# A two-layer hybrid attention step: compression pages before value pages, and a softmax and sums moved between products

## The chip, the cores and the metric

The kernel runs on one core of a Trainium2 chip. TensorE (PE in the profile) multiplies matrices, ScalarE (ACT) applies functions, VectorE (DVE) works elementwise and reduces, GpSimd (POOL) works elementwise and also requests loads, SyncE (SP) only requests loads and stores, and 16 DMA engines move the data. Each engine runs its own instructions in order and waits on semaphores for the others. The metric is the device time of one execution in microseconds (us), the median of several.

## The reference

One inference step for 256 prompt tokens and 8 samples of 4 new tokens, each sample with 1024 past tokens in paged caches. Only layer 0's attention and layer 1's compression of the cache matter here:

```
# layer 0: heads 0-7 stick-breaking, heads 8-15 block-sparse (MoBA), over past + new keys
z = q . k * scale ; w = exp(log_sigmoid(z) + log_gap)             # stick-breaking weights
gate = q . mean(k of a block of 256) ; keep the best 3 of 4 blocks ; p = softmax(kept scores)
o = w . v  and  p . v
# layer 1: keys and values of the cache compressed, independent of layer 0
blocks = 32 tokens, stride 16, of the paged k_cmp or v_cmp, plus a position term
k_cmp, v_cmp = silu(blocks @ w1) @ w2
...
h = h + o @ w_out ; h = h + swiglu(rms_norm(h))                   # both layers
```

Everything is float32.

## The kernel before

Layer 0's decode attention first walks the key cache: 16 chunks (`k0`), each a 2 MB load that TensorE transposes and multiplies with the queries (`decode_k0`). The eight samples are two groups of four; chunks 0 to 7 give the scores of group 0, chunks 8 to 15 those of group 1. The softmax of a group is `sigmoids0` and `exp0` on ScalarE, `scores0` (copies of the block-sparse scores), `blocks0` (block selection and maximum), `sticks0` (the stick-breaking scan) and `soft0` on VectorE. Group 0's lies among the last key chunks, group 1's right after them.

Then comes a list of `steps` (lines 286 to 317), which the engines walk alike. The value cache of layer 0 is read in 16 steps V0 to V15 (2 MB each, four requests of SP; a sample pair's heads are picked after every fourth). Layer 1's compression of the cache, which needs nothing of layer 0, is woven into them: eight pairs cmp0 to cmp7 (two samples each, keys first, then values), each 16 pages of 128 KB, eight requested by SP and eight by GpSimd (line 2139). In this text T(k,g) is the transpose step g of pair k (`("turned", k, g)`, eight of them, `turn_cmp`), evicted by ScalarE and VectorE half each (`keep_cmp`, line 1826); P(i) is product i of 64, eight to a pair, done in two halves (line 899). Products need sums of the transposed pages: `sum_chunks` on VectorE for the first sample of a pair (line 1841, for pairs 0 and 4 also 1844), `sum_second` on GpSimd for the other (line 2097). T(k+1,0) to T(k+1,7) stand between the first products of pair k: T(1,0) ahead of P1, T(2,0) ahead of P8, T(3,0) ahead of P16, T(4,0) ahead of P24. `second` is the second layer of the compression, two products later than its input. Turned weights of group 1 (`turn_weights0`) stand at products 20 to 25. V_AFTER says after which product a value step stands.

All these loads go through one ring of three slots (`plan`, lines 313 to 330 and 358 to 392): the loads stand in the order of their steps, load n goes to slot n mod 3 and is requested when the load three before it has been used. SP requests in the order of the plan; GpSimd requests its pages pair by pair, and after those of pair k does the four sums of pair k - 1. TensorE takes a pair only when all 16 of its pages are there:

```
if name in landed_half:
    eng.wait_ge(s_half[s], landed_half[name])
...
if 8 * kp + g == 1:          # turn_cmp: the bank of T(0,1) held the new tokens' scores
    pe.wait_ge(r_ps[0], 6)
    pe.wait_ge(r_sg, 6)
```

`r_ps` counts VectorE's reads of the scores, `r_sg` ScalarE's.

Of the kernel before, what the change touches and what calls it, by code (L numbers as in the profile page):

```python
# [22 lines left out]
TS = NB * NQ  # L23
# [81 lines left out]
def trunk(nc, off, x_prompt, x_sample, cache_kv0, cache_kv1, state_win, page_table, w_in0, w_out0, w_in1, w_out1,  # L105
# [3 lines left out]
    with ctx:  # L109
# [75 lines left out]
        def C(name, a=0, b=None, rows=P):  # L185
            o, n = off[name]
            return ct[0:rows, o + a:o + (n if b is None else b)]
# [94 lines left out]


        EARLY_TURNS = ((12, 3), (13, 1), (13, 3), (14, 1), (14, 3), (15, 1))
        V_AFTER = {2: 3, 3: 4, 7: 5, 9: 6, 17: 7, 26: 8, 34: 9, 36: 10, 39: 11, 42: 12, 49: 13, 51: 14, 56: 15}
        steps = []

        def value_steps(n):
# [4 lines left out]
                if bp >= 1:  # L293
                    steps.append(("back", bp - 1))

        for n in range(2):
            value_steps(n)
        steps += [("turned", 0, g) for g in range(8)]
        steps.append(("sums", 0))
        value_steps(2)  # L300
        for i in range(64):
            kp, a = i // 8, i % 8
            ta = a - (kp == 0)
# [853 lines left out]
        def _(act):  # L1157
# [270 lines left out]
            exp0(0)  # L1428
            keep_k0(11, 16)
            sigmoids0(1)  # L1430
            exp0(1)
            for step in steps:
                if step[0] == "weights":
                    keep_p0(1, step[1])
                elif step[0] == "back":
                    keep_o(0, step[1])
                elif step[0] == "turned":
                    keep_cmp(*step[1:])
                elif step[0] == "product" and step[2] == 1:
                    u, si = step[1] // 4, step[1] % 4  # L1440
                    if si == 1 and u >= 1:
                        silu_cmp(u - 1)
                    if si == 3:
                        if u in (6, 7):
                            load_value_weights(u - 6)
                        double(u)
                        if u == 15:
                            silu_cmp(15)
# [46 lines left out]
        def _(dve):  # L1495
# [135 lines left out]
            def scores0(g):  # L1631

                dve.wait_ge(k_s[0], 64 * (g + 1))
                dve.wait_ge(k_n[0], g + 1)
                if g:
                    dve.wait_ge(r_t[0], 6 * g)
                for j in range(2):
                    v.tensor_copy(R[:, 3, j * 512:(j + 1) * 512], ps[2 + j][:, :]).then_inc(r_ps[0], 1)

            def blocks0(g):  # L1640

                S = R[:, 3, :]
                dve.wait_ge(r_ps[0], 3 * g + 2)
                link(v.reduce_sum(st[:, 48:52], S[:, 0:PAST].rearrange("p (n k) -> p n k", n=4), AX))
                drop_least(st[:, 48:52], 4, st[:, 76:80])
                for j in range(4):
                    ts(S[:, j * 256:(j + 1) * 256], S[:, j * 256:(j + 1) * 256], st[:, 76 + j:77 + j], None, ALU.add)
                dve.wait_ge(r_sg, 3 * (g + 1))
                tt(S[:, PAST:PAST + TS], ps[4][:, 32:64], C("newneg0", g * TS, (g + 1) * TS), ALU.add).then_inc(r_ps[0], 1)
                dve.wait_ge(r_ps[0], 3 * (g + 1))  # L1650
                link(v.reduce_max(st[:, 44:45], S[:, 0:PAST + TS], AX))
                ts(st[:, 40:41], st[:, 44:45], -SC, None, ALU.mult).then_inc(r_m[0], 1)

# [361 lines left out]
            sum_w1(0)  # L2015
            keep_k0(14, 16)
            scores0(1)
            blocks0(1)
            sticks0(1)
            soft0(1)  # L2020
            for step in steps:
                if step[0] == "pick":
                    pick(0, step[1])
                elif step[0] == "turned":
                    keep_cmp(*step[1:])
                elif step[0] == "sums":
                    for si in range(4):
                        sum_chunks(0, si)
                elif step[0] == "second":
                    keep_second(step[1])  # L2030
                elif step[0] == "product" and step[2] == 1:
                    i = step[1]
                    kp, a = i // 8, i % 8
                    if i == 63:
                        combine(15)
                    elif i and a % 4 == 0:
                        combine(i // 4 - 1)
                    if i in (31, 34):
                        sum_w1(1, i // 34)
                    sa = a - 3 - (kp == 0)  # L2040
                    if kp < 7 and 0 <= sa < 4:
                        sum_chunks(kp + 1, sa)
# [29 lines left out]
        def _(pool):  # L2072
# [13 lines left out]
                                                         smp[32 * j:32 * j + 32, full % 2, :])  # L2086
                        last.then_inc(in_q[l], 1)

            def sum_second(kp):
                pool.wait_ge(k_a[1], 8 * kp + 8)  # L2090
                pool.wait_ge(k_d[1], 8 * kp + 8)
                for si in range(4):
                    before = 4 * kp + si - XB
                    if before >= 0:
                        pool.wait_ge(c_h, 8 * (before // 4) + 4 + before % 4 + 1)
# [37 lines left out]
            for name, _, _ in ringed:  # L2133
                if name[0] != "cmp":
                    continue
                for _, freed, value in freed_before(name):
                    pool.wait_ge(freed, value)
                for dst, (c, b, pg, part) in page_jobs_cmp(ring[:, place[name], :], name[1], 1):
                    pool.dma_start(dst, c[page(pool, b, pg), :, part, :].rearrange("g s n -> (g s) n")).then_inc(s_half[place[name]], 16)  # L2139
                if name[1] >= 1:  # L2140
                    sum_second(name[1] - 1)
            sum_second(7)
            scale_by_gain(1, x2T, o_e[0])
# [70 lines left out]
```

## Time and profile before

| | |
|---|---|
| median of 3 runs | 1375.23 us (1372.79 to 1378.37) |
| the profiled execution | 1367.73 us, its span 1366.1 us |
| mean granted TensorE clock | 0.974 of 2.4 GHz |
| busy: PE, DVE, ACT, POOL | 1263.1, 781.4, 340.7, 248.9 us |

All durations in this text are of the one profiled execution; its own time is 1.6 us over its span. A timeline row is one instruction, or several alike in one; its time in brackets is how long the engine was idle before, and who released it. One matrix product on float32 is two records.

### The profile page before, as it was taken

The numbers are of one execution on the slowest core, as the hardware profiler recorded it, in microseconds if no ns is written. First come the engines' busy times: TensorE is split into PE (matmuls) and PEld (weight loads), VectorE is DVE, ScalarE is ACT, GpSimd is POOL, SyncE is SP. The second block draws the span as 40 slices with busy tenths as digits, with TensorE's granted clock in tenths as the row PEclk, the third lists the DMA queues.
The fourth block names the chain that finished last, engine by engine and source line by source line (L and its number), as shares of the span: only waits on it lengthen the run. The fifth ranks groups of instructions, "written<-read, shape, count | busy, mean of one in ns | idle before, by whom it ended". The sixth has DMA issues, their size and how long they took to land.

```text
span 1366.1 us, 26295 instructions
## 1 busy us (share of the span) xinstructions
PE 1263.1 (92%) x10100; PEld 1017.2 (74%) x10100; DVE 781.4 (57%) x1634; ACT 340.7 (25%) x895; POOL 248.9 (18%) x324
## 2 busy tenths in 40 slices
PE   7997898959997999999999999977789899999998
PEld 4454576746797788799999975555545568999998
DVE  1804646585666572377777528559634317768754
ACT  2124534342332331110000011258643301000000
POOL 0103000054332330211111011052022211112100
PEclk9999799989998999999999999999999999999999
DMA  7437798886535755335444533272056753535351
GB/s 260 144 112 265 250 329 287 276 292 202 196 124 189 244 187 184 123 124 164 145 143 143 178 133 134 69 211 69 1 183 202 234 185 124 183 127 166 128 170 36
DMA packets 151071, 236.12 MB, mean 173 GB/s; under 512 B 10626, under 2 KB 113282, under 8 KB 150530
## 3 DMA queue, kind: packets, MB, share of 16 engines
q1 hardware_dynamic: 138914, 203.09, 44.9%
q0 software_dynamic: 7872, 29.26, 6.3%
q10 hardware_dynamic: 4160, 2.10, 0.6%
q8 instruction: 80, 1.31, 0.4%
q14 instruction: 45, 0.37, 0.1%
HBM read 229.09 MB, written 13.64 MB: 178 GB/s over the span
## 4 chain that ended last, share of the span: by engine, by line
PE 82%; DVE 6%; ACT 4%; DMA 3%; issue 2%; SPq 2%; POOL 0%; POOLq 0%; ACTq 0%; DVEq 0%
PE ps L805 20%; PE ps L588 11%; PE ps L833 11%; PE ps L553 11%; PE ps L899 8%; PE ps L771 5%; PE ps L783 2%; PE ps L695 2%; ACT big L1161 2%; PE ps L1030 2%; PE ps L594 2%; PE ps L747 1%; DMA proj<-in_cmp_w 1%; DMA ring<-in_cache_kv 1%; PE ps L1071 1%
## 5 line engine op out<-in xcount | busy, mean ns | idle before, releaser
L899 PE MATMUL ps<-big,proj 128*128 128x168 f32 (+1 forms) x1024 | 160.7, 310 | 9.6 <-DMA proj<-in_cmp_w 7.8
L553 PE MATMUL ps<-ct,ring 128*128 128x128 f32 x960 | 142.2, 286 | 22.9 <-DMA ring<-in_cache_kv 10.7
L588 PE MATMUL ps<-ring,xT 128*128 128x512 f32 (+1 forms) x384 | 161.7, 577 | 0.7 <-DMA ring<-in_w_in 0.7
L899 PEld LDWEIGHTS ps<-big,proj 128*128 128x128 f32 x1024 | 150.0, 192 | 13.0 <-DMA proj<-in_cmp_w 8.0
L553 PEld LDWEIGHTS ps<-ct,ring 128*128 128x128 f32 x960 | 109.3, 144 | 64.6 <-issue 41.4
L588 PEld LDWEIGHTS ps<-ring,xT 128*128 128x128 f32 x384 | 70.3, 193 | 79.8 <-issue 78.0
L805 PE MATMUL ps<-kT,proj 128*128 128x144 f32 x960 | 124.1, 286 | 0.0
L805 PEld LDWEIGHTS ps<-kT,proj 128*128 128x128 f32 x960 | 120.3, 190 | 0.0
L1161 ACT ACTIVATE big<-ps 128x512 f32<-128x512 f32 (+3 forms) x172 | 87.0, 532 | 103.7 <-PE ps L553 103.0
L2110 POOL TENSOR_TENSOR big<-rows 128x576 f32<-128x576 f32 x22 | 51.0, 2318 | 261.4 <-DVE rows L1740 228.1
L805 PE MATMUL ps<-xT,ring 128*128 128x144 f32 x640 | 84.9, 286 | 0.0
L1323 ACT ACTIVATE rows<-rows 128x576 f32<-128x576 f32 x22 | 15.0, 683 | 266.3 <-DVE rows L1740 255.5
L805 PEld LDWEIGHTS ps<-xT,ring 128*128 128x128 f32 x640 | 81.2, 190 | 0.2
L1622 DVE COPY big<-ps 128x512 f32<-128x512 f32 x64 | 43.9, 691 | 55.2 <-PE ps L553 55.2
L2139 POOL DMA_DIRECT2D ring<-in_cache_kv x64 | 34.6, 541 | 221.3 <-issue 220.7
L553 PE MATMUL ps<-ct,rows 128*128 128x128 f32 (+2 forms) x272 | 45.3, 305 | 27.3 <-DVE rows L1932 9.1
L2097 POOL TENSOR_TENSOR big<-pq 128x672 f32<-128x672 f32 x32 | 56.1, 1763 | 74.1 <-ACT pq L1161 39.0
L771 PE MATMUL ps<-xT,ring 128*128 128x288 f32 x256 | 64.5, 414 | 0.9 <-ACT xT L1161 0.9
L553 PEld LDWEIGHTS ps<-ct,rows 128*128 128x128 f32 (+2 forms) x272 | 31.5, 147 | 39.6 <-DVE rows L1932 12.3
L771 PEld LDWEIGHTS ps<-xT,ring 128*128 128x128 f32 x256 | 49.5, 194 | 14.9 <-ACT xT L1161 1.1
L1841 DVE TENSOR_TENSOR big<-kT 128x672 f32<-128x672 f32 x32 | 55.2, 1739 | 6.1 <-PE ps L899 5.8
L2180 POOL DMA_DIRECT2D ring<-in_cache_kv x64 | 34.3, 537 | 122.6 <-issue 67.2
(296 smaller groups left out, 2081.1 us busy)
## 6 DMA issues: line engine op xcount, KB each, us to landing
ring<-in_cache_kv SPq DMA_DIRECT2D x128, 512.0 KB, 5.8
ring<-in_w_gu SPq DMA_DIRECT2D x44, 1024.0 KB, 7.8
ring<-in_w_in SPq DMA_DIRECT2D x11, 2048.0 KB, 7.9
ring<-in_w_down SPq DMA_DIRECT2D x16, 1408.0 KB, 6.9
ring<-in_cache_kv SPq DMA_DIRECT2D x128, 128.0 KB, 3.5
ring<-in_cache_kv POOLq DMA_DIRECT2D x128, 128.0 KB, 3.3
ring<-in_w_out SPq DMA_DIRECT2D x4, 2048.0 KB, 9.6
ring<-in_state_win SPq DMA_DIRECT2D x16, 512.0 KB, 5.4
```

What stands on the lines that cost most here:

```text
L553: return nc.tensor.transpose(out, in_, C("ident", 0, rows, rows))
L588: last = mm(ps[b + t][:, 0:w], xT[:, k, t * P:(t + 1) * P], src[:, k, :], start=k == 0, stop=k == KD - 1)
L771: last = mm(ps[4 + j][:, 0:T], src[:, k, j * P:(j + 1) * P], oT[:, k, :], start=k == 0, stop=k == KD - 1)
L805: last = mm(out[x], lhs[x][:, k, y, :], rhs[x][:, k, :], start=k == 0, stop=k == 3)
L833: last = mm(out[x], lhs[x][:, k, :], rhs[x][:, k, :], start=k == 0, stop=k == HK - 1)
L899: last = mm(cmp_out(u, si, n), w1s(s, o)[:, hf * P:(hf + 1) * P], XS[(4 * kp + si) % XB][:, o, 0:n], start=o == 0, stop=o == 7)
L1161: return f(out, in_, ACT.Copy)
L1622: v.tensor_copy(KT[:, cc % 2, p, :], ps[5 + i % 3][:, :]).then_inc(k_d[0], 1)
L1841: last = tt(X[:, :, 0:84].rearrange("p o (h m) -> p h o m", h=NKV), a, b, op)
L2097: nc.gpsimd.tensor_tensor(XS[(4 * kp + si) % XB][:, :, 84:168].rearrange("p o (h m) -> p h o m", h=NKV), a, b, op).then_inc(c_g, 1)
L2110: nc.gpsimd.tensor_tensor(big[:, 2 * T * n:2 * T * (n + 1)], R[:, 1, 0:2 * T], R[:, 2, 0:2 * T], ALU.mult).then_inc(u_e[l], 1)
L2139: pool.dma_start(dst, c[page(pool, b, pg), :, part, :].rearrange("g s n -> (g s) n")).then_inc(s_half[place[name]], 16)
```

## The change

- The order of steps. Before: V0, V1, T(0,0..7), the first sums, V2, P0, ... with V3 and V4 after P2 and P3, V5 after P7, V6 after P9, V7 after P17. After: T(0,0), V0, T(0,1..7), V1, the first sums, P0, ... with V2 after P2, V3 after P6, V4 after P9, V5 after P12, V6 after P16, V7 after P18. From V8 on nothing moves. The plan of the ring follows the steps.
- Of group 1's softmax only the copies of the scores, and with them the read of the new tokens' scores (`new0`), stay ahead of the steps. `blocks0(1)` is done at product 7, `exp0(1)` at product 9, `soft0(1)` at product 14, `sticks0(1)` at product 15.
- GpSimd does the four sums of pair 0 among its eight requests for pair 1: one each ahead of requests 0, 1, 3 and 5. Before, they stood behind the eight.

```
-        V_AFTER = {2: 3, 3: 4, 7: 5, 9: 6, 17: 7, 26: 8, 34: 9, 36: 10, 39: 11, 42: 12, 49: 13, 51: 14, 56: 15}
+        V_AFTER = {2: 2, 6: 3, 9: 4, 12: 5, 16: 6, 18: 7, 26: 8, 34: 9, 36: 10, 39: 11, 42: 12, 49: 13, 51: 14, 56: 15}
...
-        for n in range(2):
-            value_steps(n)
-        steps += [("turned", 0, g) for g in range(8)]
+        steps.append(("turned", 0, 0))
+        value_steps(0)
+        steps += [("turned", 0, g) for g in range(1, 8)]
+        value_steps(1)
         steps.append(("sums", 0))
-        value_steps(2)
         for i in range(64):
...
             sigmoids0(1)
-            exp0(1)
             for step in steps:
...
                     u, si = step[1] // 4, step[1] % 4
+                    if step[1] == 9:
+                        exp0(1)
                     if si == 1 and u >= 1:
                         silu_cmp(u - 1)
...
                     v.tensor_copy(R[:, 3, j * 512:(j + 1) * 512], ps[2 + j][:, :]).then_inc(r_ps[0], 1)
+                if g:
+                    new0(g)
+
+            def new0(g):
+
+                dve.wait_ge(r_sg, 3 * (g + 1))
+                tt(R[:, 3, PAST:PAST + TS], ps[4][:, 32:64], C("newneg0", g * TS, (g + 1) * TS), ALU.add).then_inc(r_ps[0], 1)
 
             def blocks0(g):
...
-                    ts(S[:, j * 256:(j + 1) * 256], S[:, j * 256:(j + 1) * 256], st[:, 76 + j:77 + j], None, ALU.add)
-                dve.wait_ge(r_sg, 3 * (g + 1))
-                tt(S[:, PAST:PAST + TS], ps[4][:, 32:64], C("newneg0", g * TS, (g + 1) * TS), ALU.add).then_inc(r_ps[0], 1)
-                dve.wait_ge(r_ps[0], 3 * (g + 1))
+                    last = ts(S[:, j * 256:(j + 1) * 256], S[:, j * 256:(j + 1) * 256], st[:, 76 + j:77 + j], None, ALU.add)
+                if g == 0:
+                    new0(0)
+                    dve.wait_ge(r_ps[0], 3)
+                else:
+                    link(last)
...
             scores0(1)
-            blocks0(1)
-            sticks0(1)
-            soft0(1)
             for step in steps:
...
                         sum_w1(1, i // 34)
+                    if i == 7:
+                        blocks0(1)
+                    if i == 14:
+                        soft0(1)
+                    if i == 15:
+                        sticks0(1)
                     sa = a - 3 - (kp == 0)
...
-            def sum_second(kp):
+            def sum_second(kp, lo=0, hi=4):
...
-                for si in range(4):
+                for si in range(lo, hi):
...
-                for dst, (c, b, pg, part) in page_jobs_cmp(ring[:, place[name], :], name[1], 1):
+                for n, (dst, (c, b, pg, part)) in enumerate(page_jobs_cmp(ring[:, place[name], :], name[1], 1)):
+                    if name[1] == 1 and n in (0, 1, 3, 5):
+                        sum_second(0, (n + 1) // 2, (n + 1) // 2 + 1)
                     pool.dma_start(dst, c[page(pool, b, pg), :, part, :].rearrange("g s n -> (g s) n")).then_inc(s_half[place[name]], 16)
-                if name[1] >= 1:
+                if name[1] >= 2:
                     sum_second(name[1] - 1)
```

## Rows read from the trace of the kernel before

**Rows 1.** Page, part 4: the chain that ended last, by engine.
```profile
PE 82%; DVE 6%; ACT 4%; DMA 3%; issue 2%; SPq 2%; POOL 0%; POOLq 0%; ACTq 0%; DVEq 0%
```

**Rows 2.** TensorE's timeline, 205 to 320 us: start, length, instruction, count, [idle before, releaser].
```profile
254.89 1.09 PE L553 MATMUL ps<-ct,ring 128*128 128x128 f32 x8
...
274.21 3.62 PE L747 MATMUL ps<-ring,qT 128*32 128x512 f32 x30
...
287.11 1.94 PE L553 MATMUL ps<-ct,ring 128*128 128x128 f32 x8 [9.28 <-DMA ring<-in_cache_kv]
...
298.70 2.54 PE L899 MATMUL ps<-big,proj 128*128 128x169 f32 x16 [1.81 <-DVE big L1844]
...
301.08 0.60 PE L553 MATMUL ps<-ct,ring 128*128 128x128 f32 x4
...
302.67 0.60 PE L553 MATMUL ps<-ct,ring 128*128 128x128 f32 x4
...
306.30 0.63 PE L553 MATMUL ps<-ct,ring 128*128 128x128 f32 x4 [1.88 <-DVE kT L1826]
```

**Rows 3.** TensorE's timeline, 318 to 480 us.
```profile
330.78 3.64 PE L747 MATMUL ps<-ring,qT 128*32 128x512 f32 x16 [2.85 <-DMA ring<-in_cache_kv]
...
345.20 1.92 PE L747 MATMUL ps<-ring,qT 128*32 128x512 f32 x16 [2.90 <-DMA ring<-in_cache_kv]
...
353.95 10.43 PE L899 MATMUL ps<-big,proj 128*128 128x168 f32 x72
...
370.62 1.92 PE L747 MATMUL ps<-ring,qT 128*32 128x512 f32 x16
...
372.48 1.06 PE L753 MATMUL ps<-proj,qT 32*32 32x512 f32 x8
...
392.13 0.60 PE L553 MATMUL ps<-ct,ring 128*128 128x128 f32 x4
```

**Rows 4.** Stretch: length, busy PE, PEld, DVE, ACT, POOL; PEclk, DMA share, GB/s.
```profile
330.00:332.00 2.00, 1.22 (x8) 0.40 (x12) 0.00 (x0) 0.00 (x0) 0.96 (x1) 0.50 0.73 226
```

**Rows 5.** ScalarE's timeline, 205 to 320 us.
```profile
277.68 0.32 ACT L1286 ACTIVATE rows<-ps 128x32 f32<-128x32 f32 x2
...
278.02 1.28 ACT L1291 ACT_TABLE_LOAD   x1
```

**Rows 6.** VectorE's timeline, 205 to 480 us.
```profile
275.81 1.22 DVE L1644 TENSOR_REDUCE st<-rows 128x4 f32<-128x1024 f32 x1
...
280.61 0.15 DVE L1652 TENSOR_SCALAR st<-st 128x1 f32<-128x1 f32 x1
...
283.38 1.26 DVE L1662 TENSOR_TENSOR rows<-rows 128x1056 f32<-128x1056 f32 x1
...
292.50 3.56 DVE L1826 COPY pq<-ps 64x256 f32<-64x256 f32 x8 [0.37 <-PE ps L553]
...
296.10 1.11 DVE L1841 TENSOR_TENSOR big<-kT 128x672 f32<-128x672 f32 x1
...
322.17 7.58 DVE L1841 TENSOR_TENSOR big<-kT 128x672 f32<-128x672 f32 x4
...
374.33 1.04 DVE L1679 TENSOR_REDUCE osm<-rows 128x64 f32<-128x512 f32 x1
```

**Rows 7.** GpSimd's timeline, 205 to 480 us.
```profile
296.23 8.93 POOL L2097 TENSOR_TENSOR big<-pq 128x672 f32<-128x672 f32 x4 [4.99 <-DVE pq L1826]
...
322.63 8.33 POOL L2097 TENSOR_TENSOR big<-pq 128x672 f32<-128x672 f32 x4
...
335.67 0.55 POOL L2139 DMA_DIRECT2D ring<-in_cache_kv  x1 [4.71 <-issue]
...
343.71 0.54 POOL L2139 DMA_DIRECT2D ring<-in_cache_kv  x1 [0.61 <-issue]
```

**Rows 8.** Chain in order of time: start, length, what (request to landing).
```profile
281.48 5.49 DMA ring<-in_cache_kv
```

**Rows 9.** Page, part 6: requests, size of each, median us to landing.
```profile
ring<-in_cache_kv POOLq DMA_DIRECT2D x128, 128.0 KB, 3.3
```

## What I expect of the change, and why

> **What bounds the kernel now.** I read the chain of work first: TensorE carries 82% of it [rows 1], so only what makes TensorE wait, or run slowly, can be won or lost. The change touches one stage, from the last key chunk of layer 0 to the middle of the compression products, so I then read TensorE's timeline from 250 to 400 us, looking for idle time and its releaser. It is found in these places. After the key chunks TensorE does V0 and V1 (274.2 to 277.8), then waits 9.28 us for the compression pages of pair 0 (the call cmp0, its transposes T(0,0..7)); the transposes go at the pace of their eviction; product 0 (P0) waits 1.81 for DVE's sums; T(1,2) waits 1.88 for an eviction [rows 2]. V5 waits 2.85 and V6 2.90 for value pages [rows 3]. After V5's wait the granted clock is at the lower level (0.50, 1.2 GHz) [rows 4]: V5 took 3.64 us, V6, at full clock, 1.92 [rows 3]. T(4,0) starts at 392.1 [rows 3]; from there the order of steps, slots and queues is the same in both kernels, so the difference at T(4,0) is the difference at the end.
>
> **The front of the change: pair 0.** The ring has three slots and each new load takes the slot of the load three before it. With cmp0 first it takes the slot of key chunk 13, whose last transpose ends at 256.0 [rows 2], not that of chunk 15. GpSimd needs 1.25 us from a release to its first request (V5 ends at 334.42 [rows 3], the request starts at 335.67), and 8.04 us from the first to the eighth [rows 7]; the last landed 5.49 after its issue [rows 8]. So cmp0 is there by 256.0 + 1.25 + 8.04 + 5.49 = 270.8, and SP's half, moved ahead of V0 on SP's queue, with it. V0 is requested where V1 was, and V1 was there when V0 ended at 276 [rows 2]. The 9.28 wait goes. Next late is the bank of T(0,1): it holds new-token scores that DVE must read first. That read (new0) now waits, inside scores0, for ScalarE's last sigmoid, 278.0 [rows 5]; behind it on DVE stand the evictions, and for them TensorE. Eight evictions at 3.56/4 = 0.89 us [rows 6] from 278.3 end at 285.4; before it was 296.1. P0 began 2.6 us after the evictions (296.10 [rows 6] to 298.70 [rows 2]): now at 288.0, done at 290.4. So far the change is 10.7 us ahead, less the 1.9 of V2, which stood before P0 and now comes after P2.
>
> **The back of it: pair 1.** Counted through the new order, cmp1 falls in the slot of cmp0 itself, where it had V1's, free since 277.8. Its requests can only start when T(0,7) is through (284.3), and GpSimd's first sum waits for the last eviction, 285.4. Then GpSimd does sum, request, sum, two requests, sum, two, sum, three. Four sums beside DVE's took 8.93, 2.23 each [rows 7]; DVE's four sums end about 293, so I take 2.2 + 2.2 + 1.9 + 1.5 = 7.8 (bounds 4 x 1.1 and 8.9). A request right behind a sum takes 0.55, one behind a request 1.15 [rows 7]: 4 x 0.55 + 4 x 1.15 = 6.8. The eighth is thus issued at 285.5 + 7.8 + 6.8 - 0.6 = 299.5. V2 and V3 are requested by SP from 293 on, so the DMA engines are full as they were at 281; I take that landing, 5.5, and keep the median 3.3 [rows 9] as the lower end: **T(1,0) at 305.0** (302.8 to 305). In-order TensorE has nothing else from 290.4: a wait of 14.6 us where there were 9.28. T(1,0) was at 301.1 [rows 2]. Loss: 3.9, plus 1.9 for V2. After such a wait the clock is low; at V5 that cost 1.7 on V5 itself and, my estimate from the same stretch, 0.9 behind it: 2.6. **Together 8.4 behind.** The Trainium skill, page "DMA: Bandwidth & Descriptors", section "Anatomy of one DMA — SWDGE (gpsimd) path", puts one such transfer at 2.0 us plus bytes over 436 GB/s, an estimate of 2.3 us for 128 KB. By that the sum would be 3.2 us lower; the landing above, measured under load, disagrees with it, and no part below uses it.
>
> **What it removes behind T(1,0):** the waits 1.88 [rows 2], 2.85 and 2.90 with the low clock of V5, 2.6 [rows 3]: 10.2, as V3 to V6 come later.
>
> **What it puts there.** (a) All pages now use one slot: cmp(k+1) is requested only after T(k,7). Request to landing is 1.25 + 8.04 + 3.3 to 5.5, middle 13.7. TensorE's work in between: a product is 10.26/4.5 = 2.28 and a transpose with half a product 1.59 (301.08 to 302.67). For pair 2: 1.15 + 3 products + V3 (V7 with its tail took 2.9 [rows 3]) = 10.9, wait 2.8 (1.7 to 3.9). For pair 3: 1.15 + 4 products + V5 = 12.2, wait 1.5 (0.4 to 2.6). For pair 4: 1.15 + 4 products + 1.4 of turned weights = 11.7, wait 2.0 (0.9 to 3.1). Sum 6.3. (b) The second group's softmax. It took DVE 275.8 to 285.5, wholly under the 9.28 wait, so moving it frees nothing but the evictions counted above. Block selection takes 4.95 (275.81 to 280.76), the stick scan 4.0 (280.7 to 284.6) [rows 6]. At product 7 DVE comes from picking V3's heads, which ends 1.8 after V3 [rows 3, 6], then selects, sums (1.1) and evicts T(2,0): 8.8 us after V3, where TensorE wants T(2,2) at 2.3 + 2.8 + 3.2 = 8.3. Alone that costs about 0.5. But cmp2's requests end 9.9 after T(1,7), just as selection starts, and then GpSimd's four sums run beside it. Side by side four DVE sums took 7.58, four GpSimd sums 8.33, and one DVE sum 1.11 at first [rows 6, 7]: each waits for the other. Selection under that is not shown in the trace; bounds 0 and GpSimd's four turns, some 4.5 us. I take 2.5, near the middle, since its reductions have one input and the rows show only two-input ones waiting. The same at product 15 for the stick scan, bounds 0 and 4.5; I take 2, since V6, whose requests SP sends after those of cmp3, makes TensorE wait there too. (c) The exponential between SiLUs adds one table load, 1.28 [rows 5], on ScalarE, hidden by TensorE's V4 unless the evictions behind it are late: 0 to 1.3, taken as 0, as ScalarE was idle most of that stretch. New waits: 6.3 + 2.5 + 2 = 10.8.
>
> On (b), the Trainium skill, page "SBUF — State Buffer", section "Who interferes with whom", says that a DVE instruction with two SBUF inputs, or in a two-port mode, and a GpSimd instruction that reads SBUF exclude each other for a whole instruction. The pairs of sums agree (7.58 against 4 x 1.11); for the scan and the scalings no row here shows it. Taken to the full, it would put (b) at its upper bounds.
>
> **The sum:** + 8.4 - 10.2 + 10.8 = **+9.0 us**. The profiled execution took 1367.73 with a span of 1366.1, so 1376.7 for its like; the median of the runs shown, 1375.23, is 7.5 above it, and I forecast that: **1384**. 0.5%, some 6.9 us, is about what a measurement of this kernel can tell from no change.
>
> **Rivals.** A, *the new waits are covered*: landings of 3.3 and no exclusion. Then T(1,0) comes 2.2 sooner, (a) is 3.0, (b) is 0.5: 8.4 - 2.2 - 10.2 + 3.5 = -0.5 to, with half of that relief, +4: 1375 to 1379. For it: the median landing; against: V2 and V3 load the DMA engines at that time. B, *pair 1 is not late* (the other side): if GpSimd's sums cost its requests nothing, its eighth request goes at 285.4 + 8.04 = 293.5 and T(1,0) comes at 298; the low clock may then be shorter by half. 9.0 - 7.0 - 1.3 = +0.7, and with A's relief in (a) and (b), -6.6: 1368 to 1376. It decides by one thing, whether the pages land before about 298. Against it: requests and sums are in one row on GpSimd, a sum starting at 322.63 as the request before it ends [rows 7]. C, *the clock falls again at the new waits*: V5's 2.85 us wait brought it down, V6's 2.90 did not [rows 3], so each of the waits of 2 to 5 us at T(2,0), T(2,2) and T(3,2) may cost 2.6 more; two of them, +14: 1389, and with upper bounds of (b) 1394. D, *the change doesn't do what it says*: cmp0 not there at 274. It would need 3 us more than the slowest row; then slower still.
>
> **How the numbers follow.** Forecast (+6 to +11) 0.45, A 0.25, B 0.1, C 0.18, D 0.02. Slower by over 0.5%: nearly all of the forecast, C and D, less what falls under 6.9: 0.57; within: A, most of B and that rest, 0.36; faster: B's far end, 0.07. The range, with A's lower half and C in: 1373 to 1392.
>
> **What would show it.** Right: T(0,0) straight after the keys and no wait for pages before T(0,1); evictions done near 285; P0 near 288; then the longest wait of TensorE, some 14 us for a cache page at T(1,0), ended by a request of GpSimd issued near 299.5, and a low clock behind it; short waits for pages at T(2,0), T(3,0), T(4,0) and for DVE at T(2,2) and T(3,2); T(4,0) near 401. Wrong: T(1,0) before 301, or those later waits missing, which would make it equal or faster.

## The result, and the profile after

The changed kernel takes **1381.62 us** (median; 1378.29 to 1385.68), the kernel before beside it 1372.80 (1365.68 to 1378.37): a ratio of **1.0071**, with a 95% interval from 1.0058 to 1.0084: slower, by 8.8 us between the medians and 9.7 by the ratio. The forecast was +9.0 on a median of 1375.23, so 1384; the difference came close to the forecast, and the level 2.4 lower, since the kernel before measured lower than the three runs that the forecast started from. The profiled execution of the changed kernel took 1383.38 us with a span of 1381.7.

TensorE's timeline of the changed kernel, 272 to 345 us (columns as in [rows 2]):

```profile
273.83 0.66 PE L553 MATMUL ps<-ct,ring 128*128 128x128 f32 x4
275.55 1.92 PE L747 MATMUL ps<-ring,qT 128*32 128x512 f32 x16 [1.06 <-DMA ring<-in_cache_kv]
277.79 0.66 PE L553 MATMUL ps<-ct,ring 128*128 128x128 f32 x4 [0.32 <-DVE rows L1646]
...
287.57 2.54 PE L899 MATMUL ps<-big,proj 128*128 128x169 f32 x16 [1.81 <-DVE big L1854]
301.69 1.09 PE L553 MATMUL ps<-ct,ring 128*128 128x128 f32 x4 [11.58 <-issue]
302.57 2.32 PE L899 MATMUL ps<-big,proj 128*128 128x169 f32 x8
...
309.59 1.92 PE L747 MATMUL ps<-ring,qT 128*32 128x512 f32 x16
...
331.54 0.74 PE L553 MATMUL ps<-ct,ring 128*128 128x128 f32 x4 [3.58 <-issue]
332.07 2.44 PE L899 MATMUL ps<-big,proj 128*128 128x168 f32 x8
...
337.50 0.63 PE L553 MATMUL ps<-ct,ring 128*128 128x128 f32 x4 [0.95 <-DVE kT L1836]
...
340.78 1.92 PE L747 MATMUL ps<-ring,qT 128*32 128x512 f32 x16
```

The wait of 9.28 us ahead of T(0,0) [rows 2] is gone: T(0,0) stands at 273.83 straight behind the keys, and P0 comes 11.1 us earlier. What follows is one wait of 11.58 us ahead of T(1,0), which ends at 301.69, where before T(1,0) began at 301.08 [rows 2]. "issue" means that the profile shows no releaser. That it was GpSimd's half of the pages follows from the requests: SP's last one for pair 1 had landed by 294.94, while GpSimd's eighth, issued at 295.3 (below), landed 6.3 us later, at 301.6. A half product takes 1.3 us at full clock; 2.32 at 302.57 and 2.44 at 332.07 are the low one. The same engine, 360 to 480 us:

```profile
363.80 0.63 PE L553 MATMUL ps<-ct,ring 128*128 128x128 f32 x4 [1.76 <-issue]
...
370.56 3.64 PE L747 MATMUL ps<-ring,qT 128*32 128x512 f32 x16 [3.41 <-DMA ring<-in_cache_kv]
...
381.63 1.92 PE L747 MATMUL ps<-ring,qT 128*32 128x512 f32 x16
...
403.92 1.09 PE L553 MATMUL ps<-ct,ring 128*128 128x128 f32 x4 [3.19 <-issue]
```

T(3,0), V6 and T(4,0) wait; V5's wait of before [rows 3] is gone, V6's is not. T(4,0) is 11.8 us later than in [rows 3]. The granted clock behind four of these waits (columns as in [rows 4]):

```profile
300.00:304.00 4.00, 2.31 (x10) 2.34 (x11) 0.85 (x2) 0.75 (x2) 0.00 (x0) 0.50 1.02 405
332.00:336.00 4.00, 4.00 (x20) 3.95 (x19) 3.83 (x10) 0.00 (x0) 0.21 (x1) 0.58 0.99 376
371.00:375.00 4.00, 4.00 (x20) 1.26 (x13) 1.80 (x6) 0.00 (x0) 0.00 (x0) 0.50 0.64 260
404.00:408.00 4.00, 4.00 (x20) 3.96 (x21) 1.19 (x3) 1.09 (x3) 3.90 (x8) 0.62 0.97 334
```

0.50 is the lower level, 1.2 GHz; 0.58 and 0.62 are stretches that hold a part of each. GpSimd's timeline, and then VectorE's:

```profile
285.12 2.16 POOL L2110 TENSOR_TENSOR big<-pq 128x672 f32<-128x672 f32 x1 [19.07 <-DVE pq L1836]
...
289.48 1.07 POOL L2154 DMA_DIRECT2D ring<-in_cache_kv  x2
...
294.22 1.61 POOL L2154 DMA_DIRECT2D ring<-in_cache_kv  x3
...
326.96 5.25 POOL L2110 TENSOR_TENSOR big<-pq 128x672 f32<-128x672 f32 x4
...
359.72 5.25 POOL L2110 TENSOR_TENSOR big<-pq 128x672 f32<-128x672 f32 x4
```

```profile
281.37 3.57 DVE L1836 COPY pq<-ps 64x256 f32<-64x256 f32 x8
...
327.22 1.23 DVE L1652 TENSOR_REDUCE st<-rows 128x4 f32<-128x1024 f32 x1
...
328.67 3.56 DVE L1628 SCALAR_TENSOR_TENSOR st<-st,ct 128x4 f32<-128x4 f32 x1
...
359.90 6.04 DVE L1851 TENSOR_TENSOR big<-kT 128x672 f32<-128x672 f32 x1 [0.31 <-PE ps L899]
```

The evictions of pair 0 end at 284.94 (296.1 before [rows 6]). GpSimd's eighth request for pair 1 starts at 294.22 + 2 x 0.54 = 295.3, and T(1,0) begins 6.4 us later. Its four sums of pair 1, and those of pair 2, now run back to back, 5.25 us; in [rows 7] four took 8.33 and 8.93 beside VectorE's. Beside them one small instruction of the block selection took 3.56 us, and one sum on VectorE 6.04.

### The profile page after: what moved, and what is told of

Its sections match the earlier page's. It is cut to its first block, busy times and chain, and to the rows that moved or that the text cites. A ratio compares the mean times of both kernels' runs of the same rounds, so it can differ in the third digit from the quotient of the medians.

```text
span 1381.7 us, 26299 instructions
## 1 busy us (share of the span) xinstructions
PE 1268.0 (92%) x10100; PEld 1022.1 (74%) x10100; DVE 780.2 (56%) x1634; ACT 341.7 (25%) x896; POOL 240.7 (17%) x324
## 3 DMA queue, kind: packets, MB, share of 16 engines
q8 instruction: 80, 1.31, 0.4%
## 4 chain that ended last, share of the span: by engine, by line
PE 81%; DVE 6%; ACT 4%; DMA 3%; issue 3%; SPq 2%; POOL 0%; ACTq 0%; DVEq 0%
PE ps L805 20%; PE ps L588 11%; PE ps L833 11%; PE ps L553 11%; PE ps L899 8%; PE ps L771 5%; PE ps L695 2%; PE ps L783 2%; PE ps L1030 2%; ACT big L1161 2%; PE ps L747 2%; PE ps L594 2%; DMA ring<-in_cache_kv 1%; DMA proj<-in_cmp_w 1%; PE ps L1071 1%
## 5 line engine op out<-in xcount | busy, mean ns | idle before, releaser
L899 PE MATMUL ps<-big,proj 128*128 128x168 f32 (+1 forms) x1024 | 164.0, 313 | 9.6 <-DMA proj<-in_cmp_w 7.8
L899 PEld LDWEIGHTS ps<-big,proj 128*128 128x128 f32 x1024 | 152.9, 195 | 14.7 <-DMA proj<-in_cmp_w 8.1
L588 PE MATMUL ps<-ring,xT 128*128 128x512 f32 (+1 forms) x384 | 158.7, 569 | 1.4 <-DMA ring<-in_w_in 1.4
L2110 POOL TENSOR_TENSOR big<-pq 128x672 f32<-128x672 f32 x32 | 48.3, 1525 | 66.2 <-DVE pq L1836 36.6
L1851 DVE TENSOR_TENSOR big<-kT 128x672 f32<-128x672 f32 x32 | 50.0, 1571 | 12.4 <-PE ps L899 12.1
```

Of the source, the lines that this page charges most:

```text
L588: last = mm(ps[b + t][:, 0:w], xT[:, k, t * P:(t + 1) * P], src[:, k, :], start=k == 0, stop=k == KD - 1)
L899: last = mm(cmp_out(u, si, n), w1s(s, o)[:, hf * P:(hf + 1) * P], XS[(4 * kp + si) % XB][:, o, 0:n], start=o == 0, stop=o == 7)
L1851: last = tt(X[:, :, 0:84].rearrange("p o (h m) -> p h o m", h=NKV), a, b, op)
L2110: nc.gpsimd.tensor_tensor(XS[(4 * kp + si) % XB][:, :, 84:168].rearrange("p o (h m) -> p h o m", h=NKV), a, b, op).then_inc(c_g, 1)
```

## The experiments

All times are medians, each ratio is to the kernel before on the same chip, with its 95% interval. The **stretch** is that of the profiled execution from the last scores of the keys (273.13 in the changed kernel) to T(4,0): 118.5 us before, 130.8 after.

| kernel | us | ratio to before | stretch |
|---|---|---|---|
| the change | 1381.6 | 1.0071 (1.0058 to 1.0084) | 130.8 |
| sums_behind | 1375.6 | 1.0016 (0.9996 to 1.0037) | 120.9 |
| softmax_ahead | 1390.2 | 1.0131 (1.0092 to 1.0170) | 136.0 |
| pages_alone | 1383.1 | 1.0075 (1.0053 to 1.0097) | 132.3 |
| warm | 1379.3 | 1.0045 (1.0024 to 1.0066) | 127.6 |
| slots | 1365.0 | 0.9944 (0.9922 to 0.9967) | 113.3 |
| slots_b4 | 1361.4 | 0.9928 (0.9901 to 0.9955) | 112.5 |
| slots_b4_warm | 1365.5 | 0.9947 (0.9929 to 0.9966) | 112.2 |
| sums_behind_b2 | 1371.4 | 1.0001 (0.9983 to 1.0018) | 122.3 |
| slots_b2 | 1354.3 | 0.9875 (0.9853 to 0.9897) | 106.1 |
| slots_b2_warm | 1359.3 | 0.9909 (0.9882 to 0.9936) | 105.3 |
| slots_b2_again | 1355.0 | 0.9871 (0.9846 to 0.9897) | 106.1 |
| slots_b2_warm11 | 1356.2 | 0.9878 (0.9855 to 0.9902) | 105.9 |

### sums_behind: GpSimd's sums of pair 0 behind its requests again

```
-                    if name[1] == 1 and n in (0, 1, 3, 5):
-                        sum_second(0, (n + 1) // 2, (n + 1) // 2 + 1)
...
-                if name[1] >= 2:
+                if name[1] >= 1:
                     sum_second(name[1] - 1)
```

> The changed kernel with one part undone: GpSimd's four sums of pair 0 stand behind its eight requests for pair 1 again. Theory (pair 1's pages are late because their slot is free only after T(0,7), and the sums among the requests make them later): the eighth request goes 9.3 us after the release at 283.8, at 293.1, the pages land near 297; P0 now waits for the first sum, until about 295, and T(1,0) follows it at about 298 where it was 301.7; the rest as in the changed kernel: 3 to 4 us faster than it, still 5 to 7 slower than the kernel before. Rival (the sums fit between requests and cost them nothing): T(1,0) not before 301, and the time equal to the changed kernel's or 1 to 2 us above it, since P0 comes later.

It took 6.1 us less than the changed kernel, where 3 to 4 were expected, and is not to be told from the kernel before, where it was expected 5 to 7 us slower. TensorE's timeline of this kernel:

```profile
297.97 3.94 PE L899 MATMUL ps<-big,proj 128*128 128x169 f32 x16 [9.53 <-POOL big L2110]
301.75 0.60 PE L553 MATMUL ps<-ct,ring 128*128 128x128 f32 x4
...
308.20 1.92 PE L747 MATMUL ps<-ring,qT 128*32 128x512 f32 x16
...
329.83 0.63 PE L553 MATMUL ps<-ct,ring 128*128 128x128 f32 x4 [3.25 <-issue]
...
336.10 0.63 PE L553 MATMUL ps<-ct,ring 128*128 128x128 f32 x4 [2.92 <-DVE kT L1836]
...
339.38 1.92 PE L747 MATMUL ps<-ring,qT 128*32 128x512 f32 x16
...
367.63 1.92 PE L747 MATMUL ps<-ring,qT 128*32 128x512 f32 x16 [3.59 <-DMA ring<-in_cache_kv]
375.95 1.92 PE L747 MATMUL ps<-ring,qT 128*32 128x512 f32 x16
```

The long wait now stands ahead of P0 (9.53, for the sums) and T(1,0) follows without one: while P0 waits, the pages land (GpSimd's last request starts at 295.83 and lands 4.6 us later). The low clock falls on P0 (3.94 for 2.54) and on nothing else up to T(4,0). That lets the price of the low clock in the changed kernel be read from the same work in both: from T(1,0) to V2 7.90 against 6.45, from T(2,0) to V4 (less the waits 0.95 and 2.92) 8.29 against 6.63, from V6 to V7 11.07 against 8.32. Together **5.9 us**. T(1,0) itself comes 2.6 earlier, counted from the last scores of the keys (275.80 here), although P0's low clock, 1.4 us, is in it.

So the sums among the requests make the pages of pair 1 later. Not all of the 5.9 can be laid to them: 1.45 stand behind the wait at T(1,0), but 4.4 behind the waits at T(2,0) and V6, which are about as long in both kernels (3.58 and 3.41 with the change, 3.25 and 3.59 here). Why 3.59 us ahead of V6 left the clock up here and 3.41 brought it down there, the rows don't tell. Over all runs the mean granted clock was 0.969 with the change and 0.972 here, so the clock was lower there in more than the one trace, but which of the falls come again is not shown.

### softmax_ahead and pages_alone: the other two parts

softmax_ahead puts the second group's softmax back ahead of the steps; pages_alone does that and puts the sums behind as well, so that only the order of the pages and value steps is left of the change.

```
             scores0(1)
+            blocks0(1)
+            sticks0(1)
+            soft0(1)
             for step in steps:
...
-                    if i == 7:
-                        blocks0(1)
-                    if i == 14:
-                        soft0(1)
-                    if i == 15:
-                        sticks0(1)
```

(`exp0(1)` likewise.)

> The changed kernel with the second group's softmax put back ahead of the steps, on VectorE and ScalarE. Theory (moving it is worth what it frees, the evictions of pair 0): the evictions start only near 285 and end near 292, T(0,7) and with it the requests for pair 1 come 7 us later, T(1,0) near 309 instead of 301.7; the waits for VectorE at T(2,2) and after product 16 go: 5 to 7 us slower than the changed kernel, some 15 slower than the kernel before. Rival (the softmax between products is what the changed kernel loses by, as VectorE and GpSimd hold each other up): equal to the changed kernel or faster by up to 4 us.

> The page order and the value steps as in the changed kernel, but the second group's softmax ahead of the steps again and GpSimd's sums of pair 0 behind its requests again: one of the three parts alone. If the parts add up, this is the changed kernel less what the sums cost plus what the softmax saves, from the two kernels that undo one part each: 1381.6 - 6.1 + 8.6 = about 1384. Theory: with the softmax ahead the evictions end 7 us later, P(0) waits for GpSimd's sums as it does with the sums behind alone, the last request goes out some 3 us earlier than with the sums among the requests, so T(1,0) comes 3 to 4 us earlier than with the softmax ahead alone: 1383 to 1387. Rival: once the softmax is ahead, the pages of pair 1 are not what T(1,0) waits for, and moving the sums changes nothing: 1389 to 1391.

TensorE's timeline of softmax_ahead:

```profile
284.80 1.99 PE L553 MATMUL ps<-ct,ring 128*128 128x128 f32 x8 [9.47 <-DVE kT L1835]
...
308.84 1.09 PE L553 MATMUL ps<-ct,ring 128*128 128x128 f32 x4 [12.03 <-issue]
```

With the softmax ahead, the pages of pair 0 are there but their evictions are not: 9.47 us of waiting, and the clock is low behind it. Then the wait for pair 1 comes all the same, 12.03. So the move of the softmax is what makes the earlier pages of any use. Counted from the last scores, T(1,0) comes 10.6 us later than in the changed kernel, more than the 7 expected; the time is 8.6 us above it, where 5 to 7 were expected. pages_alone lies in its expected range. With it the four combinations are complete (differences in us, from the ratios times 1372.8):

| | sums among the requests | sums behind them |
|---|---|---|
| softmax ahead | +18.0 | +10.3 |
| softmax between products | +9.7 (the change) | +2.2 |

The three parts add up, as far as the intervals tell (up to 5.4 us to either side; the two kernels with the softmax ahead ran four times each): the order of pages costs 10.3, the softmax between products gives back 8.1 to 8.3, the sums among the requests cost 7.5 to 7.7. The rival, by which the sums would not matter with the softmax ahead, falls.

### warm: unused matmuls in TensorE's waits

```
+                    if step == ("turned", 1, 0):
+                        idle_work(7, 12)
...
+                        idle_work(7, 3)          # T(2,0); as many ahead of V6 and T(4,0)
...
+            def idle_work(bank, n):
+                for _ in range(n):
+                    mm(ps[bank][:, 0:512], ident, ct[:, 0:512], start=True, stop=True)
```

> The changed kernel with matrix products that nobody uses (128 x 512, into banks that are free) in four of TensorE's waits: 12 ahead of T(1,0), 3 each ahead of T(2,0), V6 and T(4,0). They lengthen no wait if each takes 0.86 us (10.3 of the 11.6 us, 2.6 of 3.6, 3.4 and 3.2). Theory C (the clock falls at each new wait, and that is part of the loss): the rows behind the waits are at full length again (T(1,0) 0.60 not 1.09, V6 1.92 not 3.64), and 5 to 8 us come back. Rival (the low clock is hidden by evictions and pages that are late anyway): under 2 us come back.

TensorE's timeline of this kernel; the first row is the unused matmuls, whose results nothing reads:

```profile
291.21 10.46 PE L1082 MATMUL ps<-ct 128*128 128x512 f32 x24
303.68 0.63 PE L553 MATMUL ps<-ct,ring 128*128 128x128 f32 x4 [2.01 <-issue]
...
332.02 0.63 PE L553 MATMUL ps<-ct,ring 128*128 128x128 f32 x4 [0.90 <-issue]
...
338.07 1.09 PE L553 MATMUL ps<-ct,ring 128*128 128x128 f32 x4 [2.70 <-DVE kT L1850]
```

The transposes behind the waits take 0.63 again, but with T(2,0) earlier T(2,2) waits 2.70 for VectorE rather than 0.95, and the clock falls there (1.09). The stretch is 3.2 us shorter, the time 2.3 (by the ratios 3.6, and the two intervals overlap); 5 to 8 us were expected. Of the 5.9 us that the clock costs in the one trace, then, 3.2 came back in the other by keeping TensorE busy; part of the rest turned into the next wait.

### slots: pair 1 in a slot that is free early

Sums behind the requests, and the loads dealt to the ring slots in another order, c0 V0 c1 V2 V1 V3 c2 V4 V5 V6 c3 V7 c4 (c for a pair), requested by SP as c0 V0 c1 V1 V2 c2 V3 V4 V5 c3 V6 V7 c4. So c1 follows a key chunk in its slot and not c0, and GpSimd requests it from 272.7 on, before the sums. The block selection stands at product 5.

```
-        V_AFTER = {2: 2, 6: 3, 9: 4, 12: 5, 16: 6, 18: 7, 26: 8, ...
+        V_AFTER = {0: 1, 2: 2, 9: 3, 10: 4, 13: 5, 16: 6, 18: 7, 26: 8, ...
...
         steps += [("turned", 0, g) for g in range(1, 8)]
-        value_steps(1)
...
+        slot_order = "c0 V0 c1 V2 V1 V3 c2 V4 V5 V6 c3 V7 c4".split()
+        sp_order = "c0 V0 c1 V1 V2 c2 V3 V4 V5 c3 V6 V7 c4".split()
...
-                    if i == 7:
+                    if i == 5:
                         blocks0(1)
```

(The ring's plan is then built from `slot_order`, SP's requests from `sp_order`, and the sums stand as in sums_behind.)

> The changed kernel with another order of loads in the ring, and the sums of pair 0 behind the requests: pair 1 takes the slot of key chunk 15 instead of pair 0's own, V2 that of pair 0; pair 2 that of V2, V6 that of pair 2, pair 3 that of V4, and the value steps stand after products 0, 2, 9, 10, 13, 16 and 18 (V1 to V7); block selection at product 5. SP asks for V1 ahead of V2, pair 2 ahead of V3, pair 3 ahead of V6. Theory (the slot of pair 1 is the cause of the loss, and the front of the change is sound): pair 1 is there by about 286, TensorE has no wait over 3 us between T(0,0) and T(4,0), T(4,0) at 375 to 382 where the kernel before had 392 and the changed one 404: 10 to 17 us faster than the kernel before. Rival (the DMA engines are full from 256 to 290, so pages that come earlier hold up value pages): V1 or V2 waits for its pages by 5 us or more, and the time is within 5 us of the kernel before.

It is 16.6 us under the changed kernel and 0.56% under the kernel before, some 8 us where 10 to 17 were expected. T(1,0) waits for nothing, and neither do V1 and V2, so the rival falls. Slots, value steps and the place of the selection change together here: that pair 1's wait went with its slot the rows show, but no run gives the price of the slot alone. P0 waits 3.61 us, 1.8 more than in the changed kernel, as V1 now stands behind it. What it still lost shows in its timelines, TensorE's, VectorE's and GpSimd's:

```profile
325.50 1.08 PE L563 MATMUL ps<-ct,ring 128*128 128x128 f32 x4 [5.08 <-DVE kT L1846]
```

```profile
312.98 5.33 DVE L1638 SCALAR_TENSOR_TENSOR st<-st,ct 128x4 f32<-128x4 f32 x1
```

```profile
313.02 5.27 POOL L2120 TENSOR_TENSOR big<-pq 128x672 f32<-128x672 f32 x4
```

An instruction on 128 x 4 numbers, which takes 0.22 alone, started with GpSimd's four sums and ended with them; TensorE waited 5.08 us for what stood behind it.

### slots_b4 and slots_b2: the block selection earlier

```
-                    if i == 5:
+                    if i == 4:        # slots_b4; 2 in slots_b2
                         blocks0(1)
```

> The other order of ring slots, with one edit: the second group's block selection is queued on VectorE one product earlier (at product 4 rather than 5). In the other order T(2,2) waited 5.08 us, because VectorE's small selection instruction (5.33 us where it takes 0.2 alone) started as GpSimd began its four sums at 313.0 and waited until they had ended. Theory (the two engines exclude each other, and it is a matter of which comes first): the selection instruction ends before GpSimd's sums start and takes under 0.3 us, T(2,2) waits under 1 us, and the low clock behind that wait (some 2.5 us) goes too: 6 to 8 us under the other order's 1365.0, 1357 to 1360. Rival (VectorE has too much to do there, whatever the order): the sums of chunks take the 5 us in its place, T(2,2) waits 4 to 5 us as before: 1363 to 1366.

VectorE of slots_b4, and its TensorE:

```profile
311.98 0.22 DVE L1638 SCALAR_TENSOR_TENSOR st<-st,ct 128x4 f32<-128x4 f32 x1
...
312.69 6.54 DVE L1665 TENSOR_SCALAR rows<-rows,st 128x256 f32<-128x256 f32 x4
```

```profile
321.80 2.58 PE L909 MATMUL ps<-big,proj 128*128 128x168 f32 x8 [5.06 <-issue]
```

The expectation failed in an instructive way. One product earlier freed the small instruction (0.22), but GpSimd's sums (313.00, 5.29 us) then caught the next four, which take 1.14 alone and here 6.54. The wait moved from T(2,2) to product 8 and kept its size, 5.06. The time, 1361.4, lies between the two ranges expected, and the interval overlaps that of slots.

> The other order of ring slots, with the block selection at product 2 rather than 5 or 4. With it at product 4 the small instruction took 0.22 us, but the four that follow it took 6.54 us (1.14 alone) beside GpSimd's 5.29 us of sums, and TensorE waited 5.06 us ahead of product 8: the wait had moved and not gone. At product 2 the whole selection (4.6 us) ends by 306, 7 us before GpSimd's sums start at 313.0. Theory: the sums of chunks on VectorE start at 310.5, ahead of GpSimd's, and the two alternate; product 8 waits under 1 us and keeps the full clock: 5 + 2.4 = 7 us under the 1361.4 of the kernel with it at product 4, 1353 to 1356. Rival (late evictions of pair 1 in the gap, or the sums of chunks locked out in the selection's place): 1359 to 1362.

VectorE and GpSimd of slots_b2:

```profile
298.41 0.22 DVE L1638 SCALAR_TENSOR_TENSOR st<-st,ct 128x4 f32<-128x4 f32 x1
...
299.12 1.14 DVE L1665 TENSOR_SCALAR rows<-rows,st 128x256 f32<-128x256 f32 x4
...
307.19 3.11 DVE L1861 TENSOR_TENSOR big<-kT 128x672 f32<-128x672 f32 x3
310.78 1.71 DVE L1861 TENSOR_TENSOR big<-kT 128x672 f32<-128x672 f32 x1 [0.48 <-PE ps L909]
```

```profile
309.16 7.18 POOL L2120 TENSOR_TENSOR big<-pq 128x672 f32<-128x672 f32 x4
```

At product 2 the selection meets nothing: it is done 7 us before GpSimd sums, VectorE's sums of pair 1 start ahead of GpSimd's, and neither waits the other out. (A sum for pair 2, at 337.57, still took 5.17 us beside GpSimd's; TensorE shows no wait for it.) TensorE has no wait over 0.4 us from V1 to V5. 1354.3 us lies in the range expected, and slots_b2_again confirmed it (1355.0): **1.25% faster than the kernel before** (0.9875, 0.9853 to 0.9897); none here is faster.

### sums_behind_b2: the same edit in the changed kernel's order

> The changed kernel with GpSimd's sums of pair 0 behind its requests, and the second group's block selection five products earlier (at product 2, in the gap of 2.7 us that VectorE has while TensorE makes V2, when GpSimd neither sums nor requests). In the kernel with the sums behind alone the selection met GpSimd's four sums (3.58 us for one small instruction) and T(2,2) waited 2.92 us. Theory (the two engines exclude each other while GpSimd sums; only the meeting costs): the selection instruction takes 0.2 us, the sums of chunks that follow start before GpSimd's and alternate with them, T(2,2) waits under 1 us, and the time is 2 to 4 us under the 1375.5 of the kernel with the sums behind: 1372 to 1374. Rival (the wait moves on to the next instruction that needs the same port, as it did in the other order when the selection came one product earlier): 1375 to 1376.

Selection at product 2 in the kernel with the sums behind. The wait at T(2,2) went, as the theory says, yet the stretch did not get shorter (122.3 against 120.9), and the intervals of the two kernels overlap. TensorE's timeline shows where the 2.92 us went:

```profile
326.34 0.63 PE L553 MATMUL ps<-ct,ring 128*128 128x128 f32 x4 [3.56 <-issue]
...
357.76 0.65 PE L553 MATMUL ps<-ct,ring 128*128 128x128 f32 x4 [2.06 <-issue]
...
393.58 0.63 PE L553 MATMUL ps<-ct,ring 128*128 128x128 f32 x4 [2.69 <-issue]
```

T(2,0) waits 3.56 (3.25 without the edit), T(3,0) 2.06 (none), T(4,0) 2.69 (1.64). With each pair requested only when the one before it has left the same slot, the pages set the pace, and what is won between two pairs is waited for at the next.

### slots_b4_warm, slots_b2_warm, slots_b2_again, slots_b2_warm11: unused matmuls in the remaining long wait

Product 32 waits 7.5 to 8.1 us for the second half of the compression weights in every kernel above, the one before too.

```
+                    if i == 32:
+                        idle_work(cmp_out(u, 0, n), 22)     # slots_b2_warm; 11 in slots_b2_warm11; 40 in slots_b4_warm, which has 14 ahead of P0 too
+                        pe.wait_ge(s_w1, 64)
```

> As the kernel with the selection one product earlier, with unused matmuls in TensorE's two long waits: 14 of 128 columns' weights by 169 columns ahead of P(0) and 40 of 168 columns ahead of product 32, which waits 7.5 us for the second half of the compression weights. If the clock is what these waits cost beside themselves, P(0) takes 2.5 us rather than 4.7 and the three groups behind product 32 take 2.0 us less: 4 us under the kernel without them. Rival (the clock falls at the next wait all the same, or the unused work delays what it stands ahead of): within 1 us of it.

> The same with unused matmuls in one wait alone: 22 ahead of product 32, which waits 7.7 us for the second half of the compression weights. In the run before, 40 of them took 11.6 us, longer than the wait, and put the products 4 us late; 22 take 6.4 us at that rate and end inside it. If the clock is the rest of that wait's price, the three groups behind it keep their full speed: 2.0 us (2.62 for 1.31, 1.06 for 0.60, 1.56 for 1.31) under the kernel without them. Rival: the clock falls at the next wait instead: no difference.

> The other order of ring slots with the block selection at product 2, once more, as the base for the kernel beside it. If the time it gave (1354.3, ratio 0.9875 with an interval from 0.985 to 0.990) is the kernel's and not a lucky draw of the runs: 1353 to 1357. If the 22 unused matmuls' 1359.3 and this are two draws of one distribution: near 1357.

> The same with 11 unused matmuls ahead of product 32 rather than 22. With 22 the trace gave back 2 us in the stretch behind the wait, as expected (groups of 1.42, 0.60 and 1.32 us for 2.62, 1.06 and 1.62), yet the whole took 5 us more, and the profiled run was 6 us later already ahead of the change. Theory (the excess lies in stretches that the unused matmuls don't touch, and is chance): 11 of them keep the clock up as well or nearly so, and the time is 0 to 2 us under the kernel beside it. Rival (unused matmuls cost time elsewhere in step with their number): 2 to 3 us over the kernel beside it.

Product 32's first half in slots_b2, and then in slots_b2_warm:

```profile
410.90 2.62 PE L909 MATMUL ps<-big,proj 128*128 128x169 f32 x8 [7.78 <-DMA proj<-in_cmp_w]
```

```profile
416.24 1.42 PE L914 MATMUL ps<-big,proj 128*128 128x169 f32 x8 [1.41 <-DMA proj<-in_cmp_w]
```

The first was mis-sized: 40 took 11.63 us, longer than the wait, so it tells only that P0's low clock was hidden, as V1 behind it then waited 1.84 us for its page. With 22 the group behind the wait takes 1.42 us rather than 2.62, and from it to V9 it is 10.00 us rather than 11.18, 1.2 of the 2.0 expected; a transpose behind it now waits 0.51 for an eviction. Yet the time was 5.0 us higher than slots_b2's. With 11 the clock falls as without them (2.62), and the time is not to be told from slots_b2_again's. Of the excess with 22, the profiled execution was 6.2 us late at the last scores of the keys already, ahead of anything that differs. **This stays open**: the gain is seen where it should be, smaller than expected, the loss lies elsewhere, and whether the unused matmuls cause it was not shown.

## Why the prediction was right

| step of the forecast | forecast | trace of after |
|---|---|---|
| evictions of pair 0 done; P0 | 285.4; 288.0 | 284.94; 287.57 |
| GpSimd's last request for pair 1 issued | 299.5 | 295.3 |
| T(1,0) | 305.0 (302.8 to 305) | 301.69 |
| low clock behind T(1,0) | 2.6 | 1.45 |
| removed: T(1,2), V5 with its clock, V6 | 10.2 | all but V6's, which is counted below |
| (a) pages at T(2,0), T(3,0), T(4,0) | 2.8, 1.5, 2.0 | 3.58, 1.76, 3.19 |
| (b) T(2,2); T(3,2) or V6 | 2.5; 2 | 0.95; 3.41 |
| (c) table load | 0 | 0 |
| low clock at T(2,0), V6 | 0 (rival C) | 1.66, 2.75 |
| T(4,0) | 401 | 403.92 |

By the trace the sum is 0.6 (T(1,0) at 301.69 for 301.08) + 1.9 (V2) + 1.45 - 10.2 + 8.5 + 4.4 + 4.4 = +11.1, of the 11.8 seen at T(4,0), where the forecast had 9.0. **The chain of steps was right, but for the clock, which the forecast let fall only behind T(1,0); the terms that were mis-sized, T(1,0) with its clock (4.5 too high) against the clock at T(2,0) and V6 and the pages of (a) (6.6 too low), cancelled in part.** That the forecast's +9.0 meets the 8.8 between the medians to 0.2 us is luck.

- *T(1,0) came 3.3 sooner.* The term is the requests among the sums, forecast 7.8 + 6.8 us. The sums took 2.16 + 1.73 + 1.35 + 1.34 = 6.6. The requests took 0.55 + 1.07 + 1.09 + 1.61 = 4.3: the gap of 0.6 us between two requests [rows 7] vanished for all of them, not only for the one right behind a sum. The eighth request landed 6.3 us after its issue and T(1,0) began 6.4 after it, the forecast having 5.5. The Trainium skill, page "DMA: Bandwidth & Descriptors", section "Anatomy of one DMA — SWDGE (gpsimd) path", gave an estimate of 2.3 us for such a transfer; of the eight requests here the first five landed after 2.6 to 4.1 us, the last three after 5.2 to 6.3.
- *The low clock came back at T(2,0) and V6*, 4.4 us that the forecast put at zero and left to rival C. C's mechanism was real, though of its three places only T(2,0) saw a fall, and V6 and T(4,0) saw one too; its times were too high, since a fall cost 1.5 to 2.8 us and T(1,0) was not as late as in the forecast.
- (a) was low by 2.2. (b) as a whole came to 4.4 for 4.5, by chance, since it was divided otherwise: selection did wait out GpSimd's sums (3.56 us), and T(2,0)'s own wait hid most of that, while V6's wait for its page hid VectorE's delay ahead of T(3,2), most of which was not the scan (2.36) but one sum of 6.04. That the rows show only two-input instructions waiting was a misreading: in the trace of before four scalings of 128 x 8 numbers, with one input, took 1.32 to 1.35 us beside GpSimd's sums (at 297.13 to 303.87) and take 0.16 in sums_behind.
- (c): the extra table load stands at 343.11, 1.28 us, in a stretch (340 to 360 us) in which TensorE is busy throughout at full clock.

The rivals: A fails, the waits for pages came in full. B's condition, sums that cost the requests nothing, is what sums_behind builds, and 1375.6 is in its range of 1368 to 1376; in the changed kernel the eighth request went 1.8 later than B has it. D fails: the pages of pair 0 were there.

The traces differ by more than the runs: the profiled executions by 15.6 us, the medians by 8.8. At T(4,0) it is 11.8: 12.3 in the stretch, less 0.5 by which the changed kernel was ahead at its start. Behind T(4,0)'s wait the clock is low once more, which costs 1.5 us up to V8 (12.37 rather than 10.84), but by V12 (471.21 before, 483.12 after) the difference is down to 11.9 and stays so until layer 1's attention. There the other 3.7 arise, where the two kernels do the same: the granted clock of the changed kernel is 0.51 from 994 to 1002 us, and its rows from 994.66 to 1011.92 take 17.3 us; in the kernel before they take 13.6 (982.64 to 996.20) at 1.00. In ten of the fourteen profiles of this case the first of these rows takes 0.65 us, in four 1.01 to 1.12, sums_behind_b2 among them: this fall comes and goes, and nothing ties it to the change. The profiled execution of before was 5.1 under its median, that of after 1.8 over. In the profiles of the kernels above the last scores of the keys came anywhere from 269.7 to 276.3 us, ahead of all that differs: a single trace gives such a sum to a few microseconds and no better.

## What to carry to other kernels

A load made early pays only if the next one is not thereby tied to it: look up which buffer the load after the moved one gets, and when that comes free; here another deal of three slots, with the sums behind the requests and the selection at product 2, turned a change of +0.7% into -1.25%; the latter two without the deal (sums_behind_b2) gave no gain. When two engines exclude each other, moving an instruction by a little moves the wait to its neighbour; put the whole group where the other engine has nothing to do. And of a wait that can't be removed, ask what runs behind it: P0's low clock cost nothing where V1 behind it would have waited for its page anyway (slots_b4_warm), and T(1,0)'s 1.45 us where full-speed work followed.

## What the runs showed of the hardware

- **VectorE and GpSimd shut each other out for whole series of instructions.** Beside GpSimd's four sums (5.25 us), instructions of VectorE that take 0.22, 1.1 and 1.14 us took 3.56 to 5.33, 6.04 and 6.54, and a scaling of 128 x 8 numbers 1.31 to 1.50 us in the changed kernel beside sums of pair 0, 0.16 in sums_behind, where GpSimd does not sum beside it. Reductions were not held up (1.23 at 327.22, beside the sums). The forecast expected this of instructions with two inputs alone; the scalings have one. The Trainium skill, page "SBUF — State Buffer", section "Who interferes with whom", names such scalings in a two-port mode as excluding GpSimd, a reduction never, and says that whoever issues first holds the ports for the whole instruction; the rows agree, except that GpSimd held them over four instructions in a row.
- **Which of the two yields is not settled.** In [rows 6, 7] and in slots_b2 sums of both alternate (7.18 us for GpSimd's four); where VectorE came in the middle of GpSimd's series it waited the whole series out. In slots one sum on VectorE took 5.18 us though its record starts 0.17 us ahead of GpSimd's, so the first start alone doesn't decide it.
- **A request of GpSimd took 0.54 us without a gap behind a sum, and so did the next one or two, in the changed kernel** (1.07 for two, 1.61 for three), where requests alone come every 1.15 us. It is no rule: in the kernel before, at 363.46, the first request behind a sum was followed by a gap of 0.49.
